# Keys and values first, rows of the second tile in a place of their own, and products of zeros while rows come

## The edit

The order of the first two tiles becomes: transposes, keys and values of tile 0, two pooling groups, transposes, keys and values of tile 1, prologue, queries. Tile 1's rows go to a buffer of their own, `xs1` (where the first output stages lie), and their loads start once the key weights are in. Key and value weights are two DMAs with a semaphore each. GpSimd's first instruction is now the scale of block 0; the casts of weights stand between and behind the scales. Tile 1's scales are made block by block. ScalarE runs a square on a small constant before any row comes. TensorE multiplies zeros (`warm`) around the first tile's transposes. The rows of tile 2 are loaded once the last pooling weights are in.

```diff
-    out = [("tr", 0, b) for b in range(TB)] + [("zp", 0, 6), ("zp", 0, 7), ("tr", -1, 0), ("zh", 3)]
-    out += [("k", 0, 0), ("k", 0, 1), ("v", 0, 0), ("v", 0, 1)] + [("tr", -1, 1)] + [("tr", 1, b) for b in range(TB)]
-    out += [("zp", 0, 0), ("zp", 0, 1), ("zh", 0), ("k", 1, 0), ("k", 1, 1), ("v", 1, 0), ("v", 1, 1), ("kh", 0), ("kh", 1), ("vh", 0)]
-    out += [("q", t, c) for t in range(2) for c in range(4)] + [("zp", 0, 4), ("zp", 0, 5), ("zh", 2)]
-    out += [("q", 0, c) for c in range(4, 8)] + [("zp", 0, 2), ("zp", 0, 3), ("zh", 1)]
     z = [("zp", 1, c) for c in ZC]
-    out += [("q", 1, 4), ("q", 1, 5), z[0], ("q", 1, 6), ("q", 1, 7), z[1]]
+    out = [("tr", 0, b) for b in range(TB)] + [("k", 0, 0), ("k", 0, 1), ("v", 0, 0), ("v", 0, 1), ("zp", 0, 6), ("zp", 0, 7)]
+    out += [("tr", 1, b) for b in range(TB)] + [("k", 1, 0), ("k", 1, 1), ("v", 1, 0), ("v", 1, 1)]
+    out += [("tr", -1, 0), ("tr", -1, 1), ("zh", 3), ("kh", 0), ("kh", 1), ("vh", 0)]
+    out += [("q", t, c) for t in range(2) for c in range(4)] + [("zp", 0, 0), ("zp", 0, 1), ("zh", 0)]
+    out += [("q", 0, 4), ("q", 0, 5)] + [("zp", 0, 4), ("zp", 0, 5), ("zh", 2)] + [("q", 0, 6), ("q", 0, 7)]
+    out += [("zp", 0, 2), ("zp", 0, 3), ("zh", 1)] + [("q", 1, 4), ("q", 1, 5), z[0], ("q", 1, 6), ("q", 1, 7), z[1]]
     for n, stage in enumerate(("ga", "gp")):
...
     junk1 = S("junk1", [128, 2, D], BF16, 49 * KB)
+    primed = S("primed", [128, 4], BF16, 206 * KB + 1376)
+    warm = S("warm", [128, TT], BF16, 40 * KB)
     g1 = S("g1", [128, D], F32, 53 * KB)
...
     stage = S("stage", [128, NST, 4, TT], BF16, 136 * KB)
-    xh = S("xh", [128, 2, D], F32, 136 * KB)
+    xs1 = S("xs1", [128, 4, D], F32, 136 * KB)
+    xh = S("xh", [128, 2, D], F32, 152 * KB)
     uTp = S("uTp", [128, 8, 256], BF16, 57 * KB)
...
-        return 4 + b if t == -1 else b if t == 0 else 2 + 4 * t + b
+        return 8 + b if t == -1 else 4 * t + b if t < 2 else 2 + 4 * t + b
...
     def norm_of(i):
-        return (0, i) if i < 4 else (-1, i - 4) if i < 6 else divmod(i - 2, 4)
+        return divmod(i, 4) if i < 8 else (-1, i - 8) if i < 10 else divmod(i - 2, 4)
...
-        return b + 1 if t == 0 else 5 if t == -1 else 5 + t
+        return 4 * t + b + 1 if t in (0, 1) else 9 if t == -1 else 8 + t
...
-        return {"norm": 1 + t, "res": nt + 1 + t, "norm2": 2 * nt - 1 + 2 * t,
-                "res2": 2 * nt + 2 + 2 * t if t < nt - 1 else 4 * nt - 1}[kind]
+        return {"norm": max(t, 1), "res": nt + t, "norm2": 2 * nt - 2 + 2 * t,
+                "res2": 2 * nt + 1 + 2 * t if t < nt - 1 else 4 * nt - 2}[kind]
...
                  "recip", "tsum", "tables", "pooled", "pooled_out", "pooled_in", "ga_in", "merged", "relued", "ssum2", "var2",
-                 "rsq2", "u2_row", "tstg", "fss", "fvar", "frs", "final", "g1", "g2", "gfin", "wkv", "wot",
-                 "halo_z", "halo_c", "u2_out", "adds", "xh0", "xh1"]
+                 "rsq2", "u2_row", "tstg", "fss", "fvar", "frs", "final", "g1", "g2", "gfin", "wot",
+                 "halved", "halo_z", "halo_c", "u2_out", "adds", "xh0", "xh1"]
         names += sorted({s for s in led.n if s != "mm"})
...
         x_in = [st.enter_context(nc.semaphore(f"x_in{i}")) for i in range(4)]
+        x1_in = [st.enter_context(nc.semaphore(f"x1_in{i}")) for i in range(4)]
+        kv_in = [st.enter_context(nc.semaphore(f"{n}_in")) for n in ("wk", "wv")]
         h2_out = [st.enter_context(nc.semaphore(f"h2_out{i}")) for i in range(4)]
...
                 for b in range(TB):
-                    if t:
+                    if t == 2:
+                        sp.wait_ge(sems["u_row"], norm_no(0, b) + 1)
+                    elif t:
                         sp.wait_ge(sems["u_row"], norm_no(t - 1, b) + 1)
...
             norm_rows(0)
+            sp.wait_ge(kv_in[0], 16)
+            for b in range(TB):
+                sp.dma_start(out=xs1[:, b, :], in_=xo_v[TB + b]).then_inc(x1_in[b], 16)
             for b in range(2):
                 sp.dma_start(out=xh[:, b, :], in_=xp_v[b]).then_inc(sems[f"xh{b}"], 16)
-            norm_rows(1)
             sp.dma_start(out=flag[:], in_=flag_d).then_inc(sems["consts"], 16)
             sp.dma_start(out=pscale[:], in_=pscale_d).then_inc(sems["consts"], 16)
-            norm_rows(2)
             store_half("q", 0, 0)
             store_half("q", 1, 0)
+            sp.wait_ge(wpool_in[1], 16)
+            norm_rows(2)
             store_half("q", 0, 1)
...
                 if i == 0:
+                    pe.wait_ge(sems["halved"], 2)
+                    pe.wait_ge(x_in[0], 16)
+                free(key)
+                if i < 4:
+                    warm_up((12, 2, 2, 6)[i])
+                if i == 0:
                     pe.wait_ge(sems["zeroed"], 1)
-                free(key)
                 pe.wait_ge(sems["u_row"], i + 1)
...
                 mm.then_inc(sems["mm"], 1)
+                if i == 3:
+                    warm_up(3)
+
+            def warm_up(n):
+                for _ in range(n):
+                    pe.matmul(bank(order[0][7]), lhsT=warm[:, 0:128], rhs=warm[:], start=True, stop=True)
...
                 elif stage == "k":
-                    pe.wait_ge(sems["wkv"], 16)
+                    pe.wait_ge(kv_in[0], 16)
                     u_ready(t)
...
                 elif stage == "v":
+                    pe.wait_ge(kv_in[1], 16)
                     for i in range(2):
...
                     src = xh[:, b, :]
+                elif t == 1:
+                    act.wait_ge(x1_in[b], 16)
+                    src = xs1[:, b, :]
                 else:
...
                         act.wait_ge(stage_out[i], 16 * n)
+                    else:
+                        act.wait_ge(sems["u_row"], norm_no(1, 3) + 1 if i < 4 else norm_no(-1, 1) + 1)
                 return stage_buf[:, i, c % 4, :]
...
             act.dma_start(out=identf[:], in_=ident_d).then_inc(sems["ident"], 16)
+            act.wait_ge(sems["halved"], 1)
+            act.activation(out=primed[:], in_=half[:], func=AF.Square)
             for b in range(TB):
...
                     if key == ("tr", 0, 3):
+                        for b in range(TB):
+                            squares(1, b)
+                    if key == ("tr", 1, 3):
                         for b in range(2):
                             squares(-1, b)
-                    if key == ("tr", -1, 0):
-                        for b in range(TB):
-                            squares(1, b)
-                    if stage_ == "q" and key[1] == 1 and key[2] % 2 == 1:
-                        squares(2, key[2] // 2)
+                    if stage_ == "q" and key[1] == 1 and key[2] >= 4:
+                        squares(2, key[2] - 4)
                     if stage_ == "gp" and key[1] == 1 and key[2] % 2 == 1:
...
-                c, w = norm_col(t, b), 1 if t == 0 else 2 if t == -1 else 4
+                c, w = norm_col(t, b), 1 if t in (0, 1) else 2 if t == -1 else 4
                 dve.wait_ge(sems["ssum"], norm_no(t, b) + w)
...
                 dve.wait_ge(sems["rsq"], norm_group(t, b))
-                src = xh[:, b, :] if t == -1 else xs[:, b, :]
+                src = xh[:, b, :] if t == -1 else xs1[:, b, :] if t == 1 else xs[:, b, :]
                 if i >= 4:
...
-            dve.memset(half[:], -0.5)
+            dve.memset(half[:], -0.5).then_inc(sems["halved"], 1)
+            dve.memset(warm[:], 0.0).then_inc(sems["halved"], 1)
             dve.memset(KTm[:], 0.0)
             dve.memset(Vm[:], 0.0)
-            for b in range(TB):
+            variances(0, 0)
+            dve.wait_ge(sems["g1"], 16)
+            dve.wait_ge(sems["ident"], 16)
+            dve.tensor_copy(out=ident[:], in_=identf[:]).then_inc(sems["zeroed"], 1)
+            for b in range(1, TB):
                 variances(0, b)
-                if b == 0:
-                    dve.wait_ge(sems["g1"], 16)
-                    dve.wait_ge(sems["ident"], 16)
-                    dve.tensor_copy(out=ident[:], in_=identf[:]).then_inc(sems["zeroed"], 1)
-                rows(0, b)
-            variances(-1, 0)
-            for b in range(2):
-                rows(-1, b)
+                rows(0, b - 1)
+            rows(0, 3)
+            variances(1, 0)
+            for b in range(1, TB):
+                variances(1, b)
+                rows(1, b - 1)
+            rows(1, 3)
             late, step = [], 0
...
                         dense_out(key)
-                    if key == ("k", 0, 0):
-                        variances(1, 0)
-                        for b in range(TB):
-                            rows(1, b)
+                    if key == ("k", 1, 0):
+                        variances(-1, 0)
+                        for b in range(2):
+                            rows(-1, b)
                     if key == ("ga", 0, 0):
...
-                c, w = norm_col(t, b), 1 if t == 0 else 2 if t == -1 else 4
```

(20 more changed lines are left out.)

## What the kernel has to compute

```python
u = rms_norm(h, norm_mix_g)
z = u @ w_in
z_pool, z_q, z_k, z_v, z_gp, z_ga = jnp.split(z, [o1, o2, o3, o4, o5], axis=-1)
pooled = multiscale_pool(z_pool)                # window mean over 2/4/8/16 rows minus the row
mixed = jnp.einsum("blgc,gcd->blgd", pooled, pool_w).reshape(B, L, POOL_WIDTH)
y_pool = (mixed * pool_scale) @ w_pool_br
y_attn = sliding_window_attention(q, k, v, sinks, rel_bias) @ w_attn_br
merged = jax.nn.sigmoid(z_gp) * y_pool + jax.nn.sigmoid(z_ga) * y_attn
h = h + merged @ w_out
u2 = rms_norm(h, norm_mlp_g)
h = h + jnp.square(jax.nn.relu(u2 @ w_up)) @ w_down
```

## The kernel as it stood

| | |
|---|---|
| median of 3 runs | 1909.92 us (1908.02 to 1912.48) |
| profiled execution, its own time | 1909.96 us |
| its span on the slowest core (core 5) | 1908.4 us |
| spans of the 8 cores | 1898.4 to 1908.4 us |
| PE (TensorE) busy | 1847.0 us, 97% |
| DVE (VectorE), ACT (ScalarE), POOL (GpSimd) busy | 31%, 38%, 28% |
| chain that ended last | PE 90%, DMA 4%, issue 2%, ACT 2%, DVE 2% |
| DMA busy share, first 5 of 40 slices | 9, 9, 3, 5, 5 tenths |

### Profiler output for the unedited kernel

The page is one execution under the profiler, slowest core; times in us unless marked ns, Lnnn a source line. Parts: engine busy times, 40 slices in busy tenths (PEclk is TensorE's granted clock), DMA queues, the critical chain, the costliest instruction groups (busy, mean ns, idle before and its releaser), DMA issues.

```text
span 1908.4 us, 27584 instructions; the slowest of 8 cores (1898.4 to 1908.4 us)
## 1 busy us (share of the span) xinstructions
PE 1847.0 (97%) x9296; PEld 869.4 (46%) x9296; DVE 588.3 (31%) x870; ACT 721.9 (38%) x1183; POOL 529.5 (28%) x613
## 2 busy tenths in 40 slices
PE   5999999999988999999999999999999999999998
PEld 3544444444444444444444444444444444444443
DVE  3122211220365677777761121101212120121201
ACT  5343443344464666666631223140312314041220
POOL 3444344333320000000002425061432506052340
PEclk9999999999999999999999999999999999999999
DMA  9935533543859369795759821122222211222201
GB/s 221 178 122 138 131 119 106 138 126 106 166 117 226 111 192 202 192 195 170 178 157 229 155 89 51 38 67 67 89 67 88 59 42 56 67 89 67 88 1 45
DMA packets 115831, 226.26 MB, mean 119 GB/s; under 512 B 64496, under 2 KB 76912, under 8 KB 108912
## 3 DMA queue, kind: packets, MB, share of 16 engines
q1 hardware_dynamic: 100608, 187.20, 33.7%
q0 software_dynamic: 14800, 36.70, 12.7%
q10 hardware_dynamic: 288, 0.59, 0.1%
HBM read 174.13 MB, written 72.35 MB: 129 GB/s over the span
## 4 chain that ended last, share of the span: by engine, by line
PE 90%; DMA 4%; issue 2%; ACT 2%; DVE 2%; POOL 0%; DVEq 0%; ACTq 0%; SPq 0%; POOLq 0%
PE ps L603 63%; PE ps L755 23%; PE ps L706 1%; PE ps L726 1%; DMA s_h<-xs 1%; DMA pooled<-s_pooled 1%; DMA qT<-s_q 1%; PE ps L730 1%; PE ps L728 1%; ACT PT L850 1%; ACT rec L862 0%; DMA xs<-x_own 0%; DVE xs L1083 0%; DMA xs<-s_h 0%; DVE ub L933 0%
## 5 line engine op out<-in xcount | busy, mean ns | idle before, releaser
L603 PE MATMUL ps<-u2T,wup 128*128 128x512 bf16 x2048 | 445.3, 380 | 2.3 <-ACT relu L794 2.3
L755 PE MATMUL ps<-wdn,arena 128*128 128x512 bf16 x2048 | 443.3, 379 | 0.0
L1300 POOL TENSOR_TENSOR arena<-relu 128x512 bf16<-128x512 f32 x256 | 280.8, 1101 | 149.8 <-ACT relu L794 133.8
L603 PEld LDWEIGHTS ps<-u2T,wup 128*128 128x128 bf16 x2048 | 200.8, 98 | 245.4 <-issue 5.1
L755 PEld LDWEIGHTS ps<-wdn,arena 128*128 128x128 bf16 x2048 | 200.4, 98 | 241.6
L794 ACT ACTIVATE relu<-ps 128x512 f32<-128x512 f32 x256 | 152.4, 596 | 280.4 <-PE ps L603 267.7
L914 ACT ACTIVATE junk<-xs 128x1024 bf16<-128x1024 f32 x32 | 33.8, 1057 | 416.4 <-DVE xs L1169 416.4
L794 ACT ACTIVATE stage<-ps 128x512 bf16<-128x512 f32 x192 | 114.4, 597 | 196.2 <-PE ps L603 194.7
L850 ACT ACTIVATE PT<-ps 128x1024 bf16<-128x1024 f32 x128 | 124.0, 1020 | 121.6 <-PE ps L706 121.3
L1169 DVE TENSOR_TENSOR xs<-xs,ps 128x512 f32<-128x512 f32 x64 | 43.9, 686 | 386.4 <-PE ps L755 386.1
L1312 POOL TENSOR_TENSOR stat<-stat,half 128x1 f32<-128x1 f32 x32 | 17.6, 548 | 433.7 <-DVE stat L1019 433.7
(11 more groups left out here) (117 smaller groups left out, 1560.7 us busy)
## 6 DMA issues: line engine op xcount, KB each, us to landing
xs<-x_own SPq DMA_DIRECT2D x64, 512.0 KB, 9.7
xs<-s_h SPq DMA_DIRECT2D x60, 512.0 KB, 6.2
s_h<-xs SPq DMA_DIRECT2D x32, 512.0 KB, 3.9
out<-xs SPq DMA_DIRECT2D x32, 512.0 KB, 2.8
s_q<-stage SPq DMA_DIRECT2D x16, 512.0 KB, 4.0
s_pooled<-pooled_st SPq DMA_DIRECT2D x8, 1024.0 KB, 6.3
s_ga<-stage SPq DMA_DIRECT2D x16, 512.0 KB, 4.0
s_gp<-stage SPq DMA_DIRECT2D x16, 512.0 KB, 3.9
```

The source lines that it names most:

```text
L603: mm = pe.matmul(o, lhsT=lhs(kc), rhs=rhs(kc), start=(kc == 0), stop=(kc == nk - 1))
L755: mm = pe.matmul(bank(("dn", t, b, hf)), lhsT=arena[:, j * 8 + kc, b * 128:(b + 1) * 128], rhs=wdn[:, j, kc, hf * 512:(hf + 1) * 512], sta ...
L1300: pool.tensor_tensor(out=arena[:, c, :], in0=relu[:, n % 2, :], in1=relu[:, n % 2, :], op=ALU.mult).then_inc(sems["relued"], 1)
```

## Expected

TensorE, busy 97% of the span, was taken as the bound. Gains of 12.4 us in the first 61 us, less about 3 us of new waits, gave 9.4 us; with 2 us off, 1902.5 us was predicted, range 1897.5 to 1908.5.

## Measured

New time over old: 1.0031, so close to no change.

The changed kernel is slower. Nine runs gave a median of 1914.96 us (1913.58 to 1917.97), and the ratio to the kernel before is 1.0031, with a 95% interval of 1.0019 to 1.0043. The forecast was 1902.5 us.

The account below looks back on a forecast made before the run.

Parts of the forecast that it names:

- The table load and the weight cast leave the path of the first block: Kernel start: table load hidden, scale not queued behind a weight cast; first big matmuls near 19 us instead of 21.76, 2.6 us.
- The zeros keep the clock up: First tile: multiplying zeros keeps TensorE's clock up, gaining 2.8 us on the first 16 big matmuls, some 1.6 us on transposes.
- With a buffer of their own for tile 1's rows: Tile 1, at 41.84 us: rows in their own buffer remove 4.5 us of TensorE waits and 0.9 us of low clock.
- About 3 us of new waits, for emptying the transposes: First two tiles: a cost of about 3 us, for evictions behind two sets of transposes followed at once by their users.
- 9.4 us earlier like for like at the queries: Query start: 47.8 us with one pooling pair (4.1 us) moved behind, 9.4 us earlier like for like, most of it kept.
- 2 us off for weights that arrive just in time: Query weights: 2 us taken off the gain, as they took 28.4 us to land and are issued after tile 1's scales.
- Later casts and tile 2's rows come late and stall ScalarE in the queries: Query evictions: ScalarE stalls on tile 2's squares, TensorE loses some 14 us, giving 1914.5 us; slower by over 0.2%: chance 0.05.

## Afterwards

### Why the prediction was wrong

The prediction forecast 1902.5 us, 7.4 us less than before, and the kernel got about 0.3% slower (ratio 1.0031, interval 1.0019 to 1.0043).

**The main cause of the slowdown is that the key and value weights were cut by columns into two DMAs of short pieces.** These held the DMA engines while the rows of tile 1 waited. Between 11 and 30 us GpSimd's casts of weights moved 1.56 MB in 2,210 packets and took 69.0% of the time of the 16 engines on the slowest core (a mean of 65.9% on seven cores); with keys and values cast whole, 1.57 MB went in 288 packets and 48.7% (a mean of 51.1%). With the same two DMAs cut by rows of the weights, into long pieces, the ratio to the kernel before fell from 1.0027 (1.0018 to 1.0036) to 1.0008 (0.9998 to 1.0018) on one chip, and the mean span of the cores from 1909.6 to 1905.8 us, with 1905.3 us before. With one DMA for both again, the gate projection, up to whose start all kernels do the same work, started at 98.9 us instead of 103.7 on cores 4 to 7, with 99.4 us in the kernel before, and the ratio was 1.0014 (1.0004 to 1.0024). The prediction did not look at the shape of these transfers at all.

Step by step:

- *The table load and the weight cast leave the path of the first block, and the first big matmuls start 2.6 us earlier.* Right: 22.8 to 20.3 us, mean of the cores.
- *The zeros keep the clock up, 2.8 us on the first 16 big matmuls and 1.6 us on transposes.* The mechanism is right: 16 matmuls took 3.61 instead of 6.32 us, and the first four sets of transposes 2.8 instead of 4.0. The gain did not stay: without the zeros the gates started at the same 103.7 us on cores 4 to 7. What TensorE did faster, it waited for afterwards.
- *With a buffer of their own for tile 1's rows, 4.5 us of waits and 0.9 us of low clock go.* This is the step that failed. A free buffer is not landed rows. They were asked for behind the key weights, at 19.35 us on the slowest core, where the kernel before had asked one by one from 14.56 us on (same core), and they shared the engines with the casts. ScalarE squared the first of them at 31.63 us, and at 31.33 us before (mean of the 8 cores 29.0 and 29.9), and the keys of tile 1 again ran at the low clock, 5.35 us for 16 matmuls.
- *About 3 us of new waits, for emptying the transposes.* Those came to 3.1 us on the slowest core, and the kernel before had 2.8 us of the kind. What the sum had no term for came on top: 3.5 us for value and pooling weights, and 3.1 us for VectorE to empty the banks of tile 0's keys, as it had been put to tile 1's rows first. Another 3.2 us went on scaled rows. All waits behind the first landed row came to 12.9 us before the queries, against 8.4 us on the same core before.
- *9.4 us earlier like for like at the queries.* Queries started at 59.4 instead of 59.9 us with 4.1 us of work moved behind them, so 3.6 us later like for like. A wait of 0.8 us in the queries follows, and at the gates it is 4.4 us.
- *2 us off for weights that arrive just in time.* It was meant for the query weights, for which TensorE did not wait; it waited for those of values and pooling, as above.
- *Later casts and tile 2's rows come late and stall ScalarE in the queries, some 14 us*, the way named for a slower end. It did not happen: from 61 us to the gates TensorE waited 0.8 us. That the time given for it, 1914.5 us, is close to the measured 1914.96 is chance.

Would the forecast have held with the casts mended? No. With one cast the first stage was level with before, not 9 us shorter, and asking for the rows first, at 3.4 us, brought their squares to 20 us but pushed the first key matmul to 24.6 us. Behind that stood four transposes that ScalarE needs about 1 us each to empty, and 2.98 us of idling. With both edits the gates started at 100.0 us. So the forecast's order of work was held by three things in turn: the DMA engines' time, ScalarE's emptying of four blocks in a row, and the clock that falls in each of those gaps. How much each is worth by itself was not isolated. Nor was it tried to let VectorE empty tile 0's keys before it scales tile 1's rows; with one cast this wait was still 3.2 us as a mean of the cores. And what the zeros cost or give behind the gates stays open: the kernel without them had a ratio of 1.0020 (1.0008 to 1.0032), on a chip on which the change was not run.

### What to carry to other kernels

Before giving a load its own buffer or an earlier place, ask when its bytes can arrive: add up the time that everything issued ahead of it holds the DMA engines, not its megabytes. When a weight is cut in two so that the first use can start sooner, cut it along the axis that leaves each piece long; look at packets and share of each queue, before and after. And count a faster engine as a gain only if the next thing it needs is already there: zeros that kept TensorE warm ahead of a wait gave nothing here.

### What was not expected of the hardware

The price of short pieces. For the same bytes, 1.56 and 1.57 MB, the casts in some 2,200 packets took a mean of 65.9% of 19 us of the 16 engines on seven cores of the change, 12.5 us, and those in 288 packets 51.1%, 9.7 us, with keys and values cast whole. Worked out from these, it is 2.8 us for 1,928 more packets, an estimate of some 23 ns of one engine for each. The pieces were 512 bytes where they land. The Trainium skill, "DMA: Bandwidth & Descriptors", section "Specifications", gives 512 bytes and more as the size from which a transfer runs at line rate. For these casts the trace does not agree: at that size they were still clearly slower than in long pieces, and the measurement decides.
